# Reordering the memory of a partition: h, split weights and arena first, residual and raw weights last

**Profiler page.** One profiled execution on the slowest core, in us unless ns is written; L12 is line 12 of the kernel. 1 busy time (PEld: TensorE's weight loads), 2 busy tenths in 40 slices (PEclk: granted clock), 3 DMA queues, 4 the chain that ended last, 5 costly groups with the idle time before them and its releaser, 6 DMA issues. The chain is left out here.

```text
span 3578.2 us, 56582 instructions
## 1 busy us (share of the span) xinstructions
PE 3448.2 (96%) x22456; PEld 2780.9 (78%) x22456; DVE 2018.7 (56%) x2820; ACT 1212.7 (34%) x1783; POOL 360.7 (10%) x264
## 2 busy tenths in 40 slices
PE   7999999999999999999999999999988999999998
PEld 5888777878888788876678888877757787878886
DVE  6666666846665666575443433365666773464343
ACT  3222346432222322243343322233434543233231
POOL 1000003410000000000101000130103330010000
PEclk9999999999999999999999999999979999989999
DMA  6554321125553455421032222222210002223232
GB/s 246 197 193 169 125 76 71 55 93 188 188 207 139 179 191 203 156 86 54 1 112 88 96 97 106 84 88 83 63 33 6 8 6 73 95 65 100 89 99 71
DMA packets 103765, 382.75 MB, mean 107 GB/s; under 512 B 11424, under 2 KB 15136, under 8 KB 103200
## 3 DMA queue, kind: packets, MB, share of 16 engines
q1 hardware_dynamic: 103584, 380.15, 30.7%
HBM read 378.01 MB, written 2.10 MB: 106 GB/s over the span
## 5 line engine op out<-in xcount | busy, mean ns | idle before, releaser
L457 PE MATMUL bank<-h_hi,w_hi 128*128 128x512 f32 x2576 | 1015.5, 394 | 29.2 <-DVE w_lo L252 26.5
L459 PE MATMUL bank<-h_hi,w_lo 128*128 128x512 f32 x2576 | 1005.6, 390 | 0.0
L458 PE MATMUL bank<-h_lo,w_hi 128*128 128x512 f32 x2576 | 1005.3, 390 | 0.0
L252 DVE TENSOR_TENSOR w_lo<-w_raw,w_hi 128x1024 fp32r<-128x1024 f32 (+2 forms) x480 | 634.3, 1321 | 397.7 <-ACT w_hi L246 386.5
L246 ACT ACTIVATE w_hi<-w_raw 128x1024 fp32r<-128x1024 f32 (+2 forms) x475 | 521.1, 1097 | 299.8 <-PE bank L459 260.4
L457 PEld LDWEIGHTS bank<-h_hi,w_hi 128*128 128x128 f32 x2576 | 485.3, 188 | 146.5 <-DVE w_lo L252 30.0
L459 PEld LDWEIGHTS bank<-h_hi,w_lo 128*128 128x128 f32 x2576 | 485.0, 188 | 102.4
L458 PEld LDWEIGHTS bank<-h_lo,w_hi 128*128 128x128 f32 x2576 | 485.5, 188 | 100.7 <-issue 1.9
L457 PE MATMUL bank<-f_gu_hi,w_hi 128*128 128x512 f32 x704 | 278.5, 396 | 0.0
L458 PE MATMUL bank<-f_gu_lo,w_hi 128*128 128x512 f32 x704 | 278.2, 395 | 0.0
L459 PE MATMUL bank<-f_gu_hi,w_lo 128*128 128x512 f32 x704 | 278.2, 395 | 0.0
(11 more groups left out here) (645 smaller groups left out, 4759.4 us busy)
## 6 DMA issues: line engine op xcount, KB each, us to landing
ada_tiles<-in_ada SPq DMA_DIRECT2D x180, 512.0 KB, 4.3
w_raw<-in_gu SPq DMA_DIRECT2D x176, 512.0 KB, 4.4
w_raw<-in_dn SPq DMA_DIRECT2D x64, 704.0 KB, 5.0
w_raw<-in_w_ff SPq DMA_DIRECT2D x64, 512.0 KB, 3.5
w_raw<-in_w_hyb SPq DMA_DIRECT2D x36, 512.0 KB, 3.4
w_raw<-in_w_rkv SPq DMA_DIRECT2D x24, 512.0 KB, 3.5
w_raw<-in_w_attn SPq DMA_DIRECT2D x20, 512.0 KB, 3.5
w_raw<-in_w_hout SPq DMA_DIRECT2D x16, 512.0 KB, 3.4
```

What stands on the lines that cost most here:

```text
L252: K.nc.vector.tensor_tensor(K.w_lo[:, half, 0:kb * P], K.w_raw[:, slot, 0:kb * P], K.w_hi[:, half, 0:kb * P].bitcast(F32), ALU.subtract).t ...
L457: nc.tensor.matmul(K.ps[bank][:], wh, hi, start=start, stop=False)
L458: nc.tensor.matmul(K.ps[bank][:], wh, lo, start=False, stop=False)
L459: last_mm = nc.tensor.matmul(K.ps[bank][:], wl, hi, start=False, stop=stop)
```

**Starting point.**

- median of 3 runs: 3586.7 us (3583.77 to 3587.64)
- span of the profiled execution: 3578.2 us
- TensorE matmuls busy: 3448.2 us, 96%, 22456 instructions
- TensorE weight loads busy: 2780.9 us, 78%
- VectorE, ScalarE, GpSimd busy: 2018.7 us (56%), 1212.7 us (34%), 360.7 us (10%)
- read from HBM: 378.01 MB, 106 GB/s over the span

**Task.**

```python
for layer in range(DEPTH):
    mod = (c_act @ ada_w[layer] + ada_b[layer]).reshape(bsz, N_SUB, 3, D_MODEL)[:, :, :, None, :]
    def modulate(t, sub):
        return rms_norm(t, norm_g[layer, sub]) * (1.0 + mod[:, sub, 1]) + mod[:, sub, 0]
    h = modulate(x, 0)
    x = x + HALF_STEP * (1.0 + mod[:, 0, 2]) * swiglu(h, ffn_w_gate[layer, 0], ffn_w_up[layer, 0], ffn_w_down[layer, 0])
    h = modulate(x, 1)
    ...   # y: hybrid mixer (LRU and SSD) in even layers, mLSTM in odd ones
    x = x + (1.0 + mod[:, 1, 2]) * y.astype(x.dtype)
    h = modulate(x, 2)
    x = x + HALF_STEP * (1.0 + mod[:, 2, 2]) * swiglu(h, ffn_w_gate[layer, 1], ffn_w_up[layer, 1], ffn_w_down[layer, 1])
...
# second block: dilated attention beside an RWKV-7 mixer, then a squared-ReLU FFN
f = jnp.square(jax.nn.relu(h @ w_ff1[l])) @ w_ff2[l]
```

**Change tried.** The order of the tensors in a partition changes; sizes, instructions and their order stay. Rounded, from the base of the usable memory:

| | before, KB | after, KB |
|---|---|---|
| residual | 0 to 16 | 164 to 180 |
| h_hi, h_lo | 16 to 48 | 0 to 32 |
| w_raw | 48 to 70 | 180 to 202 |
| w_hi, w_lo | 70 to 92 | 32 to 54 |
| columns, constants, small tensors | 92 to 98 | 202 to 208 |
| arena | 98 up to the end | 54 to 164 |

```diff
+ARENA_BYTES = 110 * 1024
...
-    K.x = sb("residual", [P, DC, S])
     K.h_at = (K.top[0] + 31) // 32 * 32
     K.h_hi = sb("h_hi", [P, DC, S], F32R)
     K.h_lo_at = (K.top[0] + 31) // 32 * 32
     K.h_lo = sb("h_lo", [P, DC, S], F32R)
-    K.w_raw_at = (K.top[0] + 31) // 32 * 32
-    K.w_raw = sb("w_raw", [P, RING, KB_MAX * P])
     K.w_hi_at = (K.top[0] + 31) // 32 * 32
     K.w_hi = sb("w_hi", [P, SPLIT, KB_MAX * P], F32R)
     K.w_lo_at = (K.top[0] + 31) // 32 * 32
     K.w_lo = sb("w_lo", [P, SPLIT, KB_MAX * P], F32R)
+    K.arena = (K.top[0] + 31) // 32 * 32
+    K.arena_end = K.top[0] = K.arena + ARENA_BYTES
+    K.x = sb("residual", [P, DC, S])
+    K.w_raw_at = (K.top[0] + 31) // 32 * 32
+    K.w_raw = sb("w_raw", [P, RING, KB_MAX * P])
     K.cols = sb("cols", [P, ncols])
     K.consts = sb("consts", [P, NCONST])
     K.mods = sb("mods", [P, 192])
...
-    K.arena = (K.top[0] + 31) // 32 * 32
...
-    K.arena = (K.top[0] + 31) // 32 * 32
+    assert K.top[0] <= nc.sbuf_usable_end, K.top[0] - nc.sbuf_usable_end
```

More of the change, by code:

```diff
@@ L1912, in mlstm @@
     M.blocks = sb("blocks", [P, 3 * MLC * ML_B])
-    assert at[0] <= nc.sbuf_usable_end, at[0] - nc.sbuf_usable_end
+    assert at[0] <= K.arena_end, at[0] - K.arena_end
     pad_done = K.sem("ml_pad_zeroed")
@@ L2971, in rwkv @@
     pp = [sb(f"pp{x}", [P, NC]) for x in range(2)]
-    assert at[0] <= K.nc.sbuf_usable_end, at[0] - K.nc.sbuf_usable_end
+    assert at[0] <= K.arena_end, at[0] - K.arena_end
     strict, pair_t, pair, causal, eye = (masks[:, n * L:(n + 1) * L] for n in range(5))
```

**Estimate beforehand.** TensorE, busy for 96% of the span, was taken as the bound. Gains of 15 us or 3.5 us by the step's place, and a possible further 79 us, stood behind a forecast of 3570 us, range 3505 to 3592; no explicit sum was given.

**After the run.** The kernel now needs 0.64% less time.

| | before | after |
|---|---|---|
| median of 6 runs | 3587.44 us (3583.77 to 3594.31) | 3566.09 us (3559.79 to 3570.0) |
| ratio, 95% interval | | 0.9936 [0.9923, 0.9949] |
| span of the profiled execution | 3578.2 us | 3563.9 us |
| TensorE matmuls busy | 3448.2 us | 3433.5 us |
| TensorE weight loads busy | 2780.9 us | 2789.0 us |

The kernel is 0.64% faster, about 21 us; the interval is 18 to 28 us. Instruction counts are the same, 56582 in all and 22456 matmuls.

What follows compares the result with a forecast made beforehand.

Steps and rivals of the forecast that it cites:

- only an effect of addresses could move it: Whole kernel: no instruction is added or removed, so only an effect of an operand's address can move the time.
- arena matmuls pay 6.7 ns each: Big matmuls streaming from the arena cost 6.7 ns more than those streaming h; about 3650 of them, 24 us.
- the height of the streamed operand makes the cost: Big matmuls: a streamed operand at 98 KB or above costs 6.7 ns more than one below 48 KB.
- a step near 96 or 64 KB: Arena: near 96 KB, 2200 matmuls gain 15 us; near 64 KB, only some 520 gain, 3.5 us.
- the weights' lower place might give 79 us more: Stationary weights, down to 32 to 54 KB: some 11,800 matmuls gain a further 79 us; one chance in four.
- both operands in one region, with 3618 us: Rival: cost when both operands share a region; about 8200 h matmuls pay 6.7 ns, 55 less 24 us, about 3618 us.

**Why the prediction was right in its number and wrong in its cause.**

**The cause of the gain.** Some 3650 big matmuls stream an operand from the arena, against stationary operands from the split weights. The change moved the start of the arena from 116544 to 71808 bytes and the weights from 88192 to 49280, and with them the distance of the arena from the weights, modulo 256, from 192 to 0. At 192 these matmuls started every 233.3 ns, at 0 every 226.7 ns. With the kernel before left as it was, and only its arena moved up by 64 bytes, which makes that distance 0, the kernel took 3559.39 us, ratio 0.9930 [0.9904, 0.9956]; the whole change has 0.9936 [0.9923, 0.9949]. Nothing else of the reordering was needed.

**That the time is bound by the pace of the big matmuls, and that only an effect of addresses could move it: right.** TensorE matmuls were busy for 96% before and after, the wait for the split weights stayed at 28 us, and the instructions are the same.

**That arena matmuls pay 6.7 ns each: right.** This was read from one stage whose first half streams from the arena, 233.6 ns a start, and whose second half streams from h's place, 226.9 ns. Some 3650 matmuls times 6.7 ns are 24 us, given as the gain "if all were cured". All were cured, and the median fell by 21.35 us, with 18 to 28 us in the interval.

**That the height of the streamed operand makes the cost: wrong, the step that failed.** The two places in that stage differed in height and in their remainder modulo 256, and the cost was put down to the height alone. From it came a step near 96 or 64 KB, and the likeliest gain was put at 15 us, or 3.5 us, because only part of the arena would come below it. After the change the low parts of the gated products begin at 116864 bytes, above the old start of the arena, and have a mean of 389 ns. The forecast of 3570 us lies 4 us from the result by luck: a share of the right total was taken for a wrong reason.

**That the weights' lower place might give 79 us more: it gave nothing.** h matmuls have a mean of 390 ns before and after. The address of the stationary operand, the weights, does matter, but by its distance from the streamed one: with the split weights alone moved by 64 bytes, the h matmuls started every 233.3 ns and the kernel took 3614.59 us, ratio 1.0087 [1.0061, 1.0113].

**That the cost might come from both operands in one region, with 3618 us: refuted.** The 3618 us were to come about because weights and h now lie low together. They do, and the h matmuls kept their 390 ns; with only the 64 bytes added to the arena of the kernel before, arena and weights both lie high and the matmuls start every 226.7 ns.

**The rule, by the runs.** In the stretches counted, in all eight kernels, the pace of the big matmuls went with the start of the streamed operand minus that of the stationary one, modulo 256: 226.5 to 226.9 ns at 0, 228.8 to 233.6 ns at the other three values. With h, weights and arena all moved by 64 bytes together, the pace stayed at 226.5 ns, ratio 0.9923 [0.9892, 0.9953], so no operand has to begin at a round address by itself. With the arena of the changed kernel moved by 128 bytes the pace was 232.0 to 233.6 ns and the gain was gone, ratio 0.9991 [0.9976, 1.0006], so 128 is not enough. A distance of 64 cost 2.1 ns, in two kernels (228.8 and 228.9 ns). The distances 0, 64, 128 and 192 were tried, in steps of 64.

**What the expectations of the tests missed.** They were made before the distance was known to count. With the arena of the changed kernel moved by 64 bytes, either the whole gain or none of it was expected to go, and about a quarter went: 3571.69 us. With the weights alone moved, either no loss or 79 us more than the changed kernel was expected; 48.5 were measured, as h came to a distance of 192 and the arena to one of 64. With h alone moved by 64 bytes, 55 us over the changed kernel were expected and 41 measured: the mean of an h matmul rose by 6 ns (390 to 396), not by the 6.7 of a steady stretch, and for the 7728 of the three largest groups that is 46 us. The rest goes with the clock: among runs with a mean granted clock of 0.983 the two kernels are 47 to 49 us apart.

**Where 10 us of the profiled execution went.** Its span fell by 14.3 us only. In it the mLSTM heads' product took 112.5 us against 102.4 before, in windows with a granted clock of 0.83 and 0.84 where the execution before shows 1.00. Runs of one kernel scatter in this way: with only the 64 bytes added to the kernel before, three runs at a mean clock of 0.983 to 0.984 took 3557.6 to 3560.4 us, and one at 0.980 took 3571.0 us.

**What stays open.** Why the distance sets the pace is not shown. The weight load of a matmul runs during the matmul before it, as in the first down projection before: one `f_gu_lo` matmul starts at 292.99 us, the weight load of the `f_gu_hi` matmul behind it starts at 292.99 us too and takes 0.19 us, and that matmul starts at 293.22 us. A load takes a mean of 188 or 189 ns for the matmuls on h and on the gated products, fast or slow, in all eight kernels. Whether this overlap has to do with the price was not tested, as no run removed it. `w_hi` and `w_lo` lie 11264 bytes apart, 44 times 256, so the runs cannot tell either whether the distance to a matmul's own weights counts or that to the weights loaded for the next.

**What to carry to other kernels.**

For back-to-back fp32r matmuls of 128x512 with a new stationary tile each, place the streamed and the stationary tensors so that their starts differ by a multiple of 256 bytes, as in the runs that had 226.5 to 226.9 ns a start; the worst distances measured, 128 and 192, had up to 233.6 ns, 3% more. Small tensors of odd size between two big ones, 5824 bytes here, shift everything behind them, so round the start of each big region to a multiple of 256, which is one line of code. And when two places differ in speed, write down the exact addresses before a theory: height, remainder and distance all change together when a layout is reordered.

**What was not expected of the hardware.**

- The pace of matmuls depends on the distance between the addresses of two operands: 227, 229, 232 to 234 and 233 to 234 ns a start at distances of 0, 64, 128 and 192 bytes modulo 256.
- The price is not symmetric: 64 costs 2.1 ns and 192, which is 64 the other way, costs 6.7 ns.
- At 64 the three products of a step are unequal in the records: with the arena of the changed kernel moved by 64 bytes they have 394, 392 and 388 ns, where all three have 389 or 390 ns at distance 0.
- The granted clock fell several times in the mLSTM heads in one execution, to means of 0.83 and 0.84 over windows of 20 us, and stayed at 1.00 in the same windows of another, with TensorE busy for 17.8 us or more of every 20 in both. The heads' product took 112.5 us there against 102.4.
